# Both ends of an expert stage: the last tile's rows scattered by TensorE, and an input tile split two chunks earlier

**Profile.** How to read it: one execution, slowest core, us unless ns; L and a number is a source line. 1 busy time by engine, 2 the same in 40 slices (tenths; PEclk the granted TensorE clock), 3 DMA queues, 4 the chain that set the end, 5 groups by cost and what they waited for, 6 DMA issues and landing times.

```text
span 1518.0 us, 18585 instructions
## 1 busy us (share of the span) xinstructions
PE 1380.8 (91%) x6639; PEld 1107.7 (73%) x6639; DVE 1054.2 (69%) x1351; ACT 750.3 (49%) x753; POOL 60.3 (4%) x97
## 2 busy tenths in 40 slices
PE   4999959999999979799999948899999999999983
PEld 1885436899999967687777735688787878878762
DVE  1586995433333366788888753878888888888864
ACT  2420253231313144556555524667777777777751
POOL 2000000400000001000000011000000000000001
PEclk8999989999999989799999977999999999999996
DMA  9888265994343323221222312989999999999963
GB/s 357 297 335 320 79 241 209 371 363 138 111 138 111 104 68 109 74 80 63 76 76 83 111 57 99 351 298 373 356 396 372 368 366 395 374 355 395 373 231 139
DMA packets 91161, 349.54 MB, mean 230 GB/s; under 512 B 6911, under 2 KB 43079, under 8 KB 61927
## 3 DMA queue, kind: packets, MB, share of 16 engines
q1 hardware_dynamic: 80672, 315.38, 56.2%
q0 software_dynamic: 8144, 26.52, 4.8%
q10 hardware_dynamic: 2295, 6.98, 1.2%
HBM read 324.01 MB, written 24.84 MB: 230 GB/s over the span
## 4 chain that ended last, share of the span: by engine, by line
PE 77%; DVE 12%; ACT 5%; issue 3%; DMA 1%; DVEq 0%; ACTq 0%; POOL 0%; POOLq 0%
PE ps L267 22%; PE ps L269 22%; PE ps L268 22%; DVE v L937 3%; DVE wl L251 2%; PE ps L1666 2%; ACT wh L245 2%; DVE hm L1321 2%; PE ps L1392 2%; PE ps L1697 1%; PE ps L1438 1%; PE ps L1670 1%; PE ps L326 1%; PE ps L1806 1%; DVE x L353 1%
## 5 line engine op out<-in xcount | busy, mean ns | idle before, releaser
L251 DVE TENSOR_TENSOR wl<-raw,wh 128x2048 fp32r<-128x2048 f32 x253 | 575.8, 2289 | 162.1 <-ACT wh L245 161.9
L245 ACT ACTIVATE wh<-raw 128x2048 fp32r<-128x2048 f32 x253 | 484.8, 1917 | 327.8 <-PE ps L269 274.7
L267 PE MATMUL ps<-wh,xgh 128*128 128x512 f32 x432 | 174.6, 404 | 5.5 <-DVE xgl L1311 5.5
L268 PE MATMUL ps<-wl,xgh 128*128 128x512 f32 x432 | 171.9, 398 | 0.0
L269 PE MATMUL ps<-wh,xgl 128*128 128x512 f32 x432 | 171.8, 398 | 0.0
L267 PE MATMUL ps<-hTh,wh 128*128 128x384 f32 x480 | 164.7, 343 | 0.0
L268 PE MATMUL ps<-hTl,wh 128*128 128x384 f32 x480 | 163.3, 340 | 0.0
L269 PE MATMUL ps<-hTh,wl 128*128 128x384 f32 x480 | 163.2, 340 | 0.0
L267 PE MATMUL ps<-wh,hgh 128*128 128x512 f32 x288 | 117.2, 407 | 10.4 <-DVE hgl L1327 6.4
L268 PE MATMUL ps<-wl,hgh 128*128 128x512 f32 x288 | 114.9, 399 | 0.0
L269 PE MATMUL ps<-wh,hgl 128*128 128x512 f32 x288 | 114.8, 399 | 0.0
(11 more groups left out here) (280 smaller groups left out, 2080.1 us busy)
## 6 DMA issues: line engine op xcount, KB each, us to landing
raw<-in_moe_w SPq DMA_DIRECT2D x180, 1024.0 KB, 6.0
raw<-in_ada_w SPq DMA_DIRECT2D x48, 1024.0 KB, 6.4
raw<-in_ffn_w SPq DMA_DIRECT2D x33, 1024.0 KB, 6.4
raw<-in_conv_pw SPq DMA_DIRECT2D x12, 1024.0 KB, 10.9
raw<-in_mla_wo SPq DMA_DIRECT2D x8, 1024.0 KB, 4.8
xs_dram<-hf POOLq DMA_DIRECT2D x14, 512.0 KB, 18.1
ys_dram<-hf POOLq DMA_DIRECT2D x14, 512.0 KB, 19.4
raw<-in_mla_wuq SPq DMA_DIRECT2D x8, 768.0 KB, 4.7
```

Of the source, the lines that this page charges most:

```text
L245: act.activation(wh[:, split_no(s) % HL, :], raw[:, s % RAW, :], ACT.Copy).then_inc(hi_made, 1)
L251: eng.tensor_tensor(wl[:, split_no(s) % HL, :], raw[:, s % RAW, :], wh[:, split_no(s) % HL, :], ALU.subtract).then_inc(lo_made, 1)
L267: nc.tensor.matmul(out_, sh, mh, start=start, stop=False)
L268: nc.tensor.matmul(out_, sh, ml, start=False, stop=False)
```

**Starting point.**

| What | Value |
|---|---|
| median of 3 runs | 1517.55 us (1517.14 to 1518.44) |
| profiled execution | 1519.81 us, span 1518.0 us |
| busy: PE, VectorE (DVE), ScalarE (ACT), GpSimd (POOL) | 1380.8, 1054.2, 750.3, 60.3 us |
| chain that ended last | PE 77%, DVE 12%, ACT 5%, issue 3%, DMA 1% |
| window 945.0 to 960.0: PE busy, granted clock | 15.00 of 15.00 us, 1.00 |
| window 984.0 to 989.0: PE busy, granted clock | 4.90 of 5.00 us, 0.51 |
| window 1472.4 to 1477.1: PE busy, granted clock | 4.69 of 4.70 us, 0.51 |
| window 1477.1 to 1491.7: PE busy, granted clock | 14.50 of 14.60 us, 1.00 |
| window 1491.7 to 1514.9: PE, DVE busy | 0.00, 11.18 us of 23.20 |

**Computes.**

```python
logits = t @ w_router                       # t: 384 x 1024, 8 experts
top_v, top_i = lax.top_k(logits, 2)
top_w = softmax(top_v)                      # two weights for each token
gates = sum(one_hot(top_i, 8) * top_w[..., None], axis=-2)
out = 0
for e in range(8):                          # w1, w3: 1024 x 1536; w2: 1536 x 1024
    out = out + gates[:, e:e+1] * ((silu(t @ w1[e]) * (t @ w3[e])) @ w2[e])
x = x + mod[5] * out                        # one gate row for tokens 0 to 127, another for the rest
```

**Modification.** The order of work changes at both ends of the stage.

At the start, the second tile's rows are turned after the tenth chunk (before: the eleventh), and split behind the high and low part of chunk 12 instead of 14. `product`, which makes the hidden rows `hm` of the first tile, stays behind the low part of chunk 14.

At the end, `ys_dram` holds the tiles but the last, whose slots stay blank there; the store of a tile moves into the next tile (or behind the last splits of `hgh`), and the gather waits for the store of the tile before the last. TensorE's last down chunks wait for one third of `hgl` at a time. The last tile's result is weighted by its slot's weight and gate, split into `yh` and `yl`, and put in token order by twelve matmuls with a 0/1 matrix `selT`. VectorE combines the gathered rows of chunks 0 and 1 ahead of that split, of chunk 2 behind it, and adds the scattered rows last. The selection, the slot weights and gates are made at the start, during the first chunks.

The diff, without the declarations of the new tiles:

```diff
...
@@ -843,20 +846,18 @@
             make_hi(act, MOE + 2)
             for k in range(2 * UP):
                 make_hi(act, MOE + k + 3)
+                if k == 2:
+                    act.wait_ge(sem("last_tile"), TC + 1)
+                    act.activation(selT[:, :], ps[:, 6, 0:T], ACT.Copy).then_inc(sem("last_tile"), 1)
                 if k == UP:
                     silu(MOE + UP, None)
-                if k == 11:
+                if k == 2 * UP - 3:
                     rows_hi(xgh[:, :, :], (sem("xg_turned"), 1))
 
-            def y_out(e, s, static, signal):
-
-                L = None if static else (e, TILE_CH)
-                act.wait_ge(chunk_used, at(s, L))
-                if not static:
-                    act.wait_ge(sem("y_stored"), at(0, (e, 16)))
-                act.activation(ybuf[:, :], ps[:, 6:8, :].rearrange("p a b -> p (a b)"), ACT.Copy).then_inc(sem("y_copied"), 1)
-                act.wait_ge(sem("y_copied"), at(2, None if static else (e, 1)))
-                act.dma_start(ys_dram[0:P, :] if static else ys_dram[ds(e * P, P), :], ybuf[:, :]).then_inc(signal, 16)
+            def store_y(src_rows, count, signal):
+
+                act.wait_ge(sem("y_copied"), count)
+                act.dma_start(src_rows, ybuf[:, :]).then_inc(signal, 16)
 
             def tile(e, static=False):
 
@@ -865,12 +866,17 @@
                     make_hi(act, NEXT + k + 3, L)
                     if k in (1, 2, 3):
                         hidden_hi(k - 1, L3)
+                    if k == 1 and not static:
+                        store_y(ys_dram[ds(e * P - P, P), :], at(1, L1), sem("y_stored"))
                     if k == UP:
                         act.wait_ge(sem("hm_made"), at(3, L3))
                         silu(NEXT + UP, L)
                     if k == 2 * UP + 2:
                         rows_hi(xgh[:, :, :], (sem("xg_turned"), at(2, L1)))
-                y_out(e, NEXT + TILE_CH, static, sem("y_stored"))
+                act.wait_ge(chunk_used, at(NEXT + TILE_CH, L))
+                if not static:
+                    act.wait_ge(sem("y_stored"), at(0, (e, 16)))
+                act.activation(ybuf[:, :], ps[:, 6:8, :].rearrange("p a b -> p (a b)"), ACT.Copy).then_inc(sem("y_copied"), 1)
 
             tile(0, static=True)
             with act.Fori(1, NE - 1) as e:
@@ -883,9 +889,11 @@
             last = more + NE - 1
             for g in range(NG):
                 hidden_hi(g, (last, 3))
+            store_y(ys_dram[ds(last * P - P, P), :], at(1, (last, 1)), sem("y_last"))
             for k in range(3):
                 make_hi(act, NEXT + k + 3, (last, TILE_CH))
-            y_out(last, NEXT + 2 * NG, False, sem("y_last"))
+            act.wait_ge(sem("y_split"), 1)
+            act.activation(yh[:, :], ybuf[:, :], ACT.Copy).then_inc(sem("y_split"), 1)
 
         @block.vector
         def _(dve):
@@ -1303,7 +1311,22 @@
             step(dve.tensor_tensor(w, has, iota[:, 0:NE].unsqueeze(1).to_broadcast(over), ALU.mult))
             step(dve.tensor_reduce(ids[:, 2:NX + 2], w, AX, ALU.add))
             dve.tensor_copy(tab[0:1, 0:NX + 2], ids[0:1, 0:NX + 2]).then_inc(sem("tab_ready"), 1)
-            dve.sem_inc(sem("y_copied"), 1)
+
+            first = jt[:, 6, 0:1]
+            step(dve.tensor_scalar(first, cum[:, NE - 1:NE], float(NE - 1), float(P), ALU.add, ALU.mult))
+            step(dve.tensor_scalar(off[:, :, :], rowf[:, :, :], first, None, ALU.subtract))
+            step(dve.scalar_tensor_tensor(out=GL[:, :, 0:1], in0=off[:, :, 0:1], scalar=0.0, in1=gap[:, :, 3:4],
+                                          op0=ALU.is_ge, op1=ALU.mult))
+            step(dve.tensor_tensor(gap[:, :, 4:5], gap[:, :, 1:2], gap[:, :, 3:4], ALU.mult))
+            step(dve.scalar_tensor_tensor(out=GL[:, :, 1:2], in0=off[:, :, 1:2], scalar=0.0, in1=gap[:, :, 4:5],
+                                          op0=ALU.is_ge, op1=ALU.mult))
+            step(dve.tensor_tensor(GL[:, :, 0:1], GL[:, :, 0:1], GL[:, :, 1:2], ALU.add))
+            step(dve.memset(GL[:, :, 1:2], 0.0))
+            step(dve.memset(GL[:, 0:1, 1:2], 1.0))
+            for c in range(TC):
+                step(dve.tensor_scalar(selL[:, c, :], iota[:, :], off[:, c, 0:1], None, ALU.is_equal))
+                dve.scalar_tensor_tensor(out=selL[:, c, :], in0=iota[:, :], scalar=off[:, c, 1:2], in1=selL[:, c, :],
+                                         op0=ALU.is_equal, op1=ALU.add).then_inc(sem("last_tile"), 1)
 
             def rows_lo(dst, hi, b, value):
 
@@ -1332,8 +1355,20 @@
             make_lo(dve, MOE + 2)
             for k in range(2 * UP):
                 make_lo(dve, MOE + k + 3)
-                if k == 11:
+                if k == 2:
+                    dve.wait_ge(sem("last_tile"), TC + 1)
+                    step(dve.tensor_copy(slot_w[:, :], ps[:, 7, 0:2]))
+                    dve.wait_ge(sem("last_tile"), TC + 2)
+                    dve.sem_inc(sem("y_copied"), 1)
+                if k == 3:
+                    dve.wait_ge(sem("gate_in"), 128)
+                    step(dve.tensor_tensor(gate_s[:, :], gate[:, 1, :], gate[:, 0, :], ALU.subtract))
+                if k == 5:
+                    step(dve.scalar_tensor_tensor(out=gate_s[:, :], in0=gate_s[:, :], scalar=slot_w[:, 1:2], in1=gate[:, 0, :],
+                                                  op0=ALU.mult, op1=ALU.add))
+                if k == 2 * UP - 3:
                     rows_lo(xgl[:, :, :], xgh[:, :, :], 0, (sem("xg_hi"), 2))
+                if k == 2 * UP - 1:
                     product(MOE + 2 * UP, None, 1)
 
             def tile(e, static=False):
@@ -1360,14 +1395,29 @@
                 hidden_lo(g, (last, 3))
             for k in range(3):
                 make_lo(dve, NEXT + k + 3, (last, TILE_CH))
-            dve.wait_ge(sem("gate_in"), 128)
-            for c in range(TC):
+
+            def combine(c):
+
                 dve.wait_ge(sem(f"y_back{c}"), 16 * TOP_K)
                 step(dve.scalar_tensor_tensor(out=yacc[:, c, :], in0=xn[:, c, :], scalar=gap[:, c, 1:2], in1=yacc[:, c, :],
                                               op0=ALU.mult, op1=ALU.add))
                 step(dve.scalar_tensor_tensor(out=yacc[:, c, :], in0=yacc[:, c, :], scalar=gap[:, c, 3:4],
                                               in1=gate[:, 1 if c == 0 else 0, :], op0=ALU.mult, op1=ALU.mult))
-                dve.tensor_tensor(x[:, c, :], x[:, c, :], yacc[:, c, :], ALU.add).then_inc(sem("moe_x"), 1)
+                step(dve.tensor_tensor(x[:, c, :], x[:, c, :], yacc[:, c, :], ALU.add))
+
+            combine(0)
+            combine(1)
+            dve.wait_ge(chunk_used, at(NEXT + 2 * NG, (last, TILE_CH)))
+            dve.wait_ge(sem("y_last"), 16)
+            dve.scalar_tensor_tensor(out=ybuf[:, :], in0=ps[:, 6:8, :].rearrange("p a b -> p (a b)"), scalar=slot_w[:, 0:1],
+                                     in1=gate_s[:, :], op0=ALU.mult, op1=ALU.mult).then_inc(sem("y_split"), 1)
+            dve.wait_ge(sem("y_split"), 2)
+            dve.tensor_tensor(yl[:, :], ybuf[:, :], yh[:, :], ALU.subtract).then_inc(sem("y_split"), 1)
+            combine(2)
+            for c in range(TC):
+                dve.wait_ge(sem("scattered"), c + 1)
+                dve.tensor_tensor(x[:, c, :], x[:, c, :], ps[:, 2 * c:2 * c + 2, :].rearrange("p a b -> p (a b)"), ALU.add)\
+                    .then_inc(sem("moe_x"), 1)
 
         @block.tensor
         def _(pe):
@@ -1809,9 +1859,16 @@
             pe.wait_ge(sem("xg_lo"), 1)
             for i in range(UP):
                 up_chunk(MOE, i, 0, hgh, hgl, None)
+                if i == 1:
+                    pe.wait_ge(sem("last_tile"), TC)
+                    for c in range(TC):
+                        pe.transpose(ps[:, 6, c * P:(c + 1) * P], selL[:, c, :], ident[:, :])
+                    for c in range(TC):
+                        last = pe.matmul(ps[:, 7, 0:2], selL[:, c, :], GL[:, c, :], start=c == 0, stop=c == TC - 1)
+                    last.then_inc(sem("last_tile"), 1)
             for i in range(UP):
                 up_chunk(MOE + UP, i, 3, hgh, hgl, None)
-                if i == UP - 2:
+                if i == UP - 3:
                     turn_rows_in(1, 16)
 
             def tile(e, static=False):
@@ -1842,10 +1899,20 @@
             last_e = more + NE - 1
             for g in range(NG):
                 turn_hidden(g, (last_e, 3))
-            pe.wait_ge(sem("hg_lo"), at(3, (last_e, 3)))
             pe.wait_ge(sem("y_copied"), at(1, (last_e, 1)))
             for i in range(2 * NG):
+                if i % 2 == 0:
+                    pe.wait_ge(sem("hg_lo"), at(i // 2 + 1, (last_e, 3)))
                 down_chunk(NEXT, i, (last_e, TILE_CH))
+            pe.wait_ge(sem("xg_lo"), at(2, (last_e, 1)))
+            pe.wait_ge(sem("last_tile"), TC + 2)
+            pe.wait_ge(sem("y_split"), 3)
+            for c in range(TC):
+                for h in range(2):
```

(15 more changed lines are left out.)

**Effect.** Faster: a run takes 0.9% less time than it did.

The changed kernel takes 1504.82 us (median of 4 runs, 1504.0 to 1505.97) where the kernel before took 1517.99 us beside it: a ratio of 0.991 with a 95% interval of 0.9892 to 0.9927, some 13 us less. The profiled execution took 1504.32 us.

A forecast was written before the change was run, and what follows sets the result against it. TensorE was taken to bound the expert stage, with chains at both ends. Start 5 us plus end 10 us gave 15 us less: 1502.5 us, range 1498.5 to 1507.5.

The forecast's parts named there:

- The end: From the last hidden rows to the last addition: the last addition ends near 1505 instead of 1514.9, a gain of 10 us.
- VectorE combine from the end of its splits on: Kernel's end: gathers land by about 1483 to 1488; VectorE, free at about 1485.7, combines two chunks to 1493.3.
- The new chain from the weighting to the last addition: Kernel's end, after two combines: weighting 1.3, high copy 1.2, low part 1.3, third combine 3.8, additions 3.9; 11.5 us.
- TensorE's earlier start on the last down chunks: Kernel's end: waiting for one third of the split hidden rows, no store ahead: about 1.8 us, last matmul ending near 1489.8.
- The start: Second tile's first chunks: of 5.5 + 2.3 us, about 5 remain gained at clock 1.00, about 2.7 if not.
- the 5.52 us stop: TensorE's wait for the second tile's low rows; splitting two chunks earlier has the rows ready in time.
- a stop of some 3 us for the hidden rows: One chunk into the second tile: TensorE, done at about 981.4, waits for rows coming near 984.1 to 985.0.
- the full clock behind that shorter stop: Chunk after the hidden-rows wait: clock stays at 1.00, so the start gains about 5 us; otherwise about 2.7.
- VectorE's added work in the first chunks: Start of the expert stage: under 5 us of added work, fitting into VectorE's idle time almost wholly.
- The way to the other side: Combines start only at about 1497, new chain behind them, start's wait only moved: about 1518 us; slower given 0.01.

**Why the prediction was right, and where its terms were off.**

The forecast was 1502.5 us, 15 us less than before, in a range of 1498.5 to 1507.5; measured were 1504.82 us, 13.2 us less. Direction and size hold. The main cause of the gain is that the gather of the finished rows runs under the last tile's down matmuls, so that VectorE combines as soon as it is free of its splits: one of the three combines runs under those matmuls, the second right behind them. With everything of the change left in and only the gather held until those matmuls were done, the kernel took 1516.08 us, so that 10 to 11 of the 13 us were gone (11.3 us more than the changed kernel, and 2.7 us less than the kernel before, which took 1518.82 us beside it). In the traces the end gained 1.1 us more than was forecast and the start 1.5 us less; that these two misses nearly cancel in the sum is luck.

- **The end, forecast 10 us, in the traces 11.1 us.** The forecast had VectorE combine from the end of its splits on without waiting for a gather, and its own work set the time from there. In the trace it doesn't wait for a gather. Counted from the first transpose of the last hidden rows, the first combine starts 20.1 us behind it, before 39.0 us; the work from there to the last addition takes 18.9 instead of 11.4 us. The new chain from the weighting to the last addition took 10.9 us (1488.09 to 1499.01), forecast 11.5. With the end as changed, but the second tile split as late as before, the kernel took 1508.67 us, 10.2 us less than the kernel before.
- **TensorE's earlier start on the last down chunks, forecast 1.8 us, traced 2.23 us (a wait of 6.39 became 4.16).** The forecast gave two causes, waiting for one third of the split hidden rows and a store no longer ahead of them, and one sum for both. Counted from the first transpose of the hidden rows, ScalarE's split starts 2.21 us earlier (2.92 instead of 5.13 us after it), since the store is out of its way. VectorE's start on the low part then trails ScalarE by 1.74 instead of 0.63 us, since it is still at a chunk. Waiting for one third saves 1.14 us. With the store put back at the end of its tile, the split came 5.13 us behind again and TensorE waited 5.22 us. Some 0.6 us more came by luck: behind the stop 8 matmuls came at the lower rate, and 10 in the trace before. A kernel that differed only at the start had 11 behind nearly the same stop (4.12 us), and its end took 43.0 instead of 42.4 us.
- **The start, forecast 5 us, in the traces 3.5 us: the mis-sized term.** The forecast rightly had the 5.52 us stop go and a stop of some 3 us for the hidden rows come; it was 2.55 us. It failed where its sum took the full clock behind that shorter stop (with the clock down it had 2.7 instead of 5 us): the next chunk took 4.44 us, 1.6 us more than the 2.88 us of the same chunk at full clock once the hidden rows were made earlier. The forecast put VectorE's added work in the first chunks at almost nothing and left out TensorE's: nine small matmuls between two chunks, some 0.9 us, against which a wait of 0.53 us for a low part went away. With the hidden rows made ahead of the low part of chunk 14, the stop and the slow chunk were gone, and the kernel took 1501.32 us.
- **The way to the other side** was that the combines start late, behind the gather, with the new chain behind them: about 1518 us. The run with the gather held is nearly that case, 1516.08 us with the start's gain kept. The changed kernel doesn't do so, since its gather starts 1.1 us after the last down matmuls begin.

The tiles between the two ends take as long as before: from the first matmul of chunk 14 to the first transpose of the last tile's hidden rows it takes 471.77 us before and 471.69 us after. So what the start gained was kept to the end, and no transfer took it back.

**What to carry to other kernels.**

Before a last result goes through memory to be reordered, ask which rows of that gather are ready earlier: gather those under the last matmuls, and bring the last tile home another way. The scatter by matmul was not faster by itself: with it, and the gather held until the last matmuls were done, the end took 55.3 us, before 53.5. What it did was to make the gather independent of the last tile. When a stop is taken out, follow the next operand in program order too: here a second stop, of 2.55 us, stood one chunk behind. Exchanging two steps of VectorE took it away and brought 3.5 us (1504.82 to 1501.32), about as much again as the earlier split (1508.67 to 1504.82).

**What the runs showed of the hardware beyond what was expected.**

**A stop of 2.4 to 2.6 us may or may not cost the clock.** Ahead of the stage's first chunk TensorE stopped 2.37 us in every traced kernel. Behind it the clock stayed at 1.00 in three of six traces (the kernel before, the changed one, the one with the tile's store put back at the end of its tile) and fell in the other three, where 940 to 950 us shows 0.83. The stop for the hidden rows, 2.55 us, was followed by a chunk of 4.44 us in the changed kernel; it was 2.54 us with the store put back, followed by one of 4.43 us, and 2.54 us where only the gather was held back, followed by one of 2.89 us. Behind the stops of 4.1 us and more the matmuls came at the lower rate in all six. So 1.5 us to either side doesn't follow from the length of such a stop, and is chance as far as these traces show. The Trainium skill, "TensorE: Matmul & The Clock Gate", section "What's actually happening", says that the hardware judges activity in a window that runs free of the kernel, so that the point of change varies between runs; these traces agree.

**A wait for the engine's own result with a DMA issue behind it, at the end of a loop's turn, lays bare the loop's instructions.** With both at the end of a tile, ScalarE needed 2.11 us from the copy to its next instruction, at the place where the program leaves the loop over the tiles; with both moved into the next tile, none. In the kernel before, the same end of a tile cost 0.68 us behind the first tile, whose code stands in no loop, 1.01 to 1.12 us between two turns of a loop, and 1.86 and 2.11 us where a loop was left. The Trainium skill, "Perfetto Trace Analysis", sections "DVE / Act Engine Instruction (TENSOR_ADD, Activation, etc)" and "DMA Instruction — HWDGE (DVE, Sync)", says that an engine's instruction waits in a queue while the sequencer goes on, and that a DMA's wait holds the sequencer itself. The traces agree as far as they go: where no such wait stood between, the next instruction followed the copy without a gap, so what the loop does there ran beside it. The profile doesn't list those instructions, and no run parts the wait from the DMA issue; of the 2.11 us the issue itself took 0.35.
